# The rows of U and of V gathered by two transfers instead of one, in an 8-core decoder trunk

## The chip, the cores and the metric

The kernel runs on 8 cores of one Trainium2 chip, with the same program on each. Every core computes 64 of the 512 tokens and the 128 before them that they need, so that no core waits for another. The time is that of the slowest core, in microseconds of the device.

## What is computed

Two layers on 512 tokens of width 1024 in float32. Layer 0 mixes tokens by differential attention, layer 1 by attention in a window of 128 with sinks; each is followed by a PEER layer and the norms. The PEER layer is what matters here: for each token and each of 8 heads it picks 16 of 16,384 experts, reads the row of each in `u_emb` and in `v_emb`, and sums V's rows with weights that come from the dot products with U's rows.

```python
def peer(x, w_query, sub_keys, u_emb, v_emb):
...
        top_s, pos = lax.top_k(cand, K)
        eidx = jnp.take_along_axis(cidx, pos, axis=-1)
        g = jax.nn.softmax(top_s, axis=-1)
        u = u_emb[eidx]
        hval = jax.nn.gelu(jnp.einsum('thkd,td->thk', u, xb, preferred_element_type=jnp.float32), approximate=False)
        w = (g * hval).astype(xb.dtype)
        return jnp.einsum('thk,thkd->td', w, v_emb[eidx])
```

## The kernel before

The first 196 us hold the projections of layer 0 and the first of its attention. Then comes the expert stage, which fills the rest. It has 8 blocks m of 32 tokens (6 of layer 0, on a core's 192 tokens, and 2 of layer 1, on its own 64) and 32 steps k in a block. The 128 partitions are 32 tokens times 4 heads, so a step handles one expert of each of these pairs, and 32 steps are 2 heads a quarter (`hh`) times 16 experts. `s` counts the steps through all blocks, 0 to 255.

A step goes through four engines:

- POOL issues one indirect transfer (L518). It reads 128 indices from `eidx` and brings for each partition one row of 8 KB from `pk_uv`, where U's row of 1024 numbers and V's row lie side by side, into slot `s % RING` of `ring`. `RING` is 5. The issue waits until the sum that used the slot is done (`pv_done`), and at k = 0 and 16 for the indices of the next half block (`idx_ready`).
- DVE waits for the landing (`got`) and makes the dot (L1253): U's half of the slot times `xrep`, the token's x, summed over the row into `h`. In the code it is `dot`.
- ACT (`weigh`) takes the GELU (L1026) and multiplies by the gate into `diag` (L1030), a 128 x 32 matrix that is zero off the token's column.
- PE (`sum_experts`, L702) multiplies `diag` with V's half of the slot into `accA`, 4 matmuls for 4 quarters of the columns (of 2 records each in the trace, as a float32 matmul runs in two passes), and counts `pv_done`.

Between the steps each engine runs stages of other work in a fixed order that `plan` writes out: the attention of the next tokens, the norms, the queries and the routing (`route`), which finds the indices of block m + 1 while block m's experts are gathered. An engine takes its instructions in this order and waits where the next one is not ready. SP loads weights by plain transfers on queue q1; the gathers run on queue q0, and both use the same 16 DMA engines. `ew_scratch`, `ew_top` and the like are tiles of the routing, `cb` and `accB` are PSUM tiles of the other stages.

## Time and profile before

| | us |
|---|---|
| median of 3 runs | 1100.75 (1097.72 to 1108.13) |
| the profiled execution, its own time | 1100.03 |
| its span (first to last instruction, core 0) | 1098.2 |
| spans of cores 0 to 7 | 1098.2, 1089.2, 1087.1, 1094.0, 1079.3, 1093.5, 1094.1, 1079.5 |
| first issue of a gather, on POOL | 195.97 |
| busy: PE, DVE, ACT, POOL | 552.7, 657.0, 433.4, 296.0 |

The profiled execution's time is 1.8 us over its span, which is what lies around the instructions. Busy time is the union of an engine's instructions, so 657.0 of 1098.2 us for DVE; none of the compute engines is busy for more than 60% of the span, while queue q0 alone takes 71.0% of the 16 DMA engines' time. Times in the views count from the start of the span of core 0, the slowest.

### The profile page before, as it was taken

The numbers are of one execution on the slowest core, as the hardware profiler recorded it, in microseconds if no ns is written. First come the engines' busy times: TensorE is split into PE (matmuls) and PEld (weight loads), VectorE is DVE, ScalarE is ACT, GpSimd is POOL, SyncE is SP. The second block draws the span as 40 slices with busy tenths as digits, with TensorE's granted clock in tenths as the row PEclk, the third lists the DMA queues.
The fourth block names the chain that finished last, engine by engine and source line by source line (L and its number), as shares of the span: only waits on it lengthen the run. The fifth ranks groups of instructions, "written<-read, shape, count | busy, mean of one in ns | idle before, by whom it ended". The sixth has DMA issues, their size and how long they took to land.

```text
span 1098.2 us, 13655 instructions; the slowest of 8 cores (1079.3 to 1098.2 us)
## 1 busy us (share of the span) xinstructions
PE 552.7 (50%) x4994; PEld 269.5 (25%) x4994; DVE 657.0 (60%) x1584; ACT 433.4 (39%) x1020; POOL 296.0 (27%) x263
## 2 busy tenths in 40 slices
PE   4968984254544545554434123373467445743332
PEld 3856752011211212211211000030233123310000
DVE  3737214748568678788368024875555776578344
ACT  3836215236624545447414112142343434343222
POOL 0000000323223333233323114334433323243441
PEclk9988986566666656666656655575576656665555
DMA  7573420799977999998998999999997999799994
GB/s 211 164 216 130 155 95 1 233 337 325 331 226 268 321 325 319 341 323 300 339 343 312 324 344 341 342 323 343 340 348 268 323 327 334 268 328 337 338 343 191
DMA packets 45042, 312.33 MB, mean 284 GB/s; under 512 B 5416, under 2 KB 6312, under 8 KB 11440
## 3 DMA queue, kind: packets, MB, share of 16 engines
q0 software_dynamic: 36864, 268.45, 71.0%
q1 hardware_dynamic: 8112, 43.02, 12.4%
q8 instruction: 39, 0.64, 0.2%
q14 instruction: 27, 0.22, 0.1%
HBM read 311.19 MB, written 0.26 MB: 284 GB/s over the span
## 4 chain that ended last, share of the span: by engine, by line
DMA 33%; DVE 29%; PE 22%; ACT 10%; issue 5%; SPq 0%; POOL 0%; DVEq 0%; POOLq 0%; ACTq 0%
DMA ring<-in_pk_uv,ew_eidx 29%; DVE ring L1253 10%; PE accA L702 6%; DMA da_w<-in_da_w 4%; PE cb L631 2%; ACT ew_by_token L1058 2%; ACT ew_gelu L1026 2%; ACT ew_diag L1030 1%; PE accB L656 1%; DVE ew_stats L1321 1%; PE cb L823 1%; PE cb L834 1%; DVE da_nmax L1288 1%; DVE cb L1283 1%; DVE da_whl L1261 1%
## 5 line engine op out<-in xcount | busy, mean ns | idle before, releaser
L518 POOL DMA_INDIRECT ring<-in_pk_uv,ew_eidx x256 | 295.2, 1153 | 780.3 <-PE accA L702 567.0
L702 PE MATMUL accA<-ring,ew_diag 128*32 128x256 f32 x2048 | 246.2, 572 | 473.5 <-ACT ew_diag L1030 472.2
L1253 DVE SCALAR_TENSOR_TENSOR ring<-ring,ew_xrep 128x1024 f32<-128x1024 f32 x256 | 310.2, 1223 | 241.2 <-DMA ring<-in_pk_uv,ew_eidx 239.3
L1026 ACT ACTIVATE ew_gelu<-sel,ew_h 128x32 f32<-128x32 f32 x256 | 81.8, 320 | 443.4 <-DVE ring L1253 439.8
L702 PEld LDWEIGHTS accA<-ring,ew_diag 128*32 128x32 f32 x2048 | 53.5, 134 | 635.9 <-ACT ew_diag L1030 586.9
L1030 ACT ACTIVATE ew_diag<-ew_gelu,ew_gates 128x32 f32<-128x32 f32 x256 | 82.3, 321 | 9.2
L1261 DVE TENSOR_TENSOR da_whl<-da_w,da_whl 128x1024 fp32r<-128x1024 f32 x24 | 29.3, 1222 | 38.9 <-ACT da_whl L901 38.8
L901 ACT ACTIVATE da_whl<-da_w 128x1024 fp32r<-128x1024 f32 x24 | 25.4, 1059 | 35.9 <-DMA da_w<-in_da_w 35.5
L1058 ACT ACTIVATE ew_by_token<-cb 32x256 f32<-32x256 f32 x48 | 18.0, 375 | 48.6 <-PE cb L631 22.0
L1026 ACT ACT_TABLE_LOAD x27 | 34.6, 1283 | 0.5
L631 PE MATMUL cb<-da_wo,da_oT 128*32 128x256 f32 x384 | 33.1, 519 | 0.6 <-ACT da_oT L962 0.6
L555 PE MATMUL accA<-da_xh,da_whl 128*128 128x512 f32 (+1 forms) x64 | 23.0, 359 | 15.2 <-DVE da_xl L1432 15.0
L656 PE MATMUL accB<-ew_wq,ew_xTb 128*32 128x256 f32 x384 | 27.9, 442 | 0.0
L555 PE MATMUL accB<-da_xh,da_whl 128*128 128x512 f32 (+1 forms) x64 | 22.5, 351 | 8.8 <-DVE da_whl L1261 8.8
L1315 DVE SCALAR_TENSOR_TENSOR ew_xB<-ew_xB,ew_by_token 32x1024 f32<-32x1024 f32 x8 | 9.7, 1213 | 23.8 <-ACT ew_by_token L1058 23.8
L557 PE MATMUL accB<-da_xh,da_whl 128*128 128x512 f32 (+1 forms) x64 | 22.4, 350 | 0.0
L556 PE MATMUL accB<-da_xl,da_whl 128*128 128x512 f32 (+1 forms) x64 | 22.4, 350 | 0.0
L556 PE MATMUL accA<-da_xl,da_whl 128*128 128x512 f32 (+1 forms) x64 | 22.3, 349 | 0.0
L557 PE MATMUL accA<-da_xh,da_whl 128*128 128x512 f32 (+1 forms) x64 | 22.2, 347 | 0.0
L927 ACT ACTIVATE da_E<-cb,da_nmax 128x512 f32<-128x512 f32 (+1 forms) x24 | 15.4, 647 | 14.2 <-DVE da_nmax L1289 14.1
L1253 DVE DVE_READ_ACCUMULATOR ring<-ring,ew_xrep 128x1 f32 x256 | 21.0, 82 | 0.0
L631 PEld LDWEIGHTS cb<-da_wo,da_oT 128*32 128x32 f32 x384 | 16.5, 152 | 17.8 <-issue 14.0
(212 smaller groups left out, 992.3 us busy)
## 6 DMA issues: line engine op xcount, KB each, us to landing
da_w<-in_da_w SPq DMA_DIRECT2D x24, 512.0 KB, 4.2
ew_sw_w<-in_sw_w SPq DMA_DIRECT2D x1, 5120.0 KB, 23.0
da_wo<-in_da_w_o SPq DMA_DIRECT2D x1, 4096.0 KB, 18.9
ring<-in_pk_uv,ew_eidx POOLq DMA_INDIRECT x256
ew_wo<-in_sw_w_o SPq DMA_DIRECT2D x1, 4096.0 KB, 39.4
ew_wq<-in_pk_wq SPq DMA_DIRECT2D x1, 4096.0 KB, 46.1
ew_wq<-in_pk_wq SPq DMA_DIRECT2D x1, 3072.0 KB, 13.3
da_x_stage<-in_x_t SPq DMA_DIRECT2D x4, 512.0 KB, 9.7
```

What stands on the lines that cost most here:

```text
L518: pool.indirect_dma_start(out=ring[s % RING], out_offset=None, in_=a[f"pk_uv{int(m >= BLOCKS0)}"], in_offset=bass.IndirectOffsetOnAxis(ap= ...
L555: pe.matmul(part, whl[:, slot, 0, cols], xh[:, c, toks], start=(c == 0), stop=False)
L556: pe.matmul(part, whl[:, slot, 0, cols], xl[:, c, toks], start=False, stop=False)
L557: last = pe.matmul(part, whl[:, slot, 1, cols], xh[:, c, toks], start=False, stop=(c == C - 1))
L631: last = pe.matmul(cb[quad, 3, 2 * P:4 * P], oT0[:, c], wo[:, c, cols], start=(c == 0), stop=(c == HEADS - 1))
L656: last = pe.matmul(accB[quad, 1, 0:D // QUARTERS], xTb[:, c], wq[:, c, cols], start=(c == 0), stop=(c == C - 1))
L702: pe.matmul(accA[quad, m % 2, 0:D // QUARTERS], diag[:, s % 4], ring[s % RING][:, D:][:, cols], start=(k == 0), stop=(k == STEPS - 1)).the ...
L1026: act.activation(spread[:, s % 4], sel[:], ACT.Gelu, scale=h[:, m % 2, at]).then_inc(gelu_done, 1)
L1030: act.activation(diag[:, s % 4], spread[:, s % 4], ACT.Copy, scale=gates[:, m % 2].rearrange("p a b -> p (a b)")[:, at]).then_inc(diag_rea ...
L1058: last = act.activation(by_token[part, cols], bank[quad, 0:D // QUARTERS], ACT.Copy)
L1253: dve.scalar_tensor_tensor(out=u, in0=u, scalar=1.0, in1=xrep[:, b], op0=ALU.mult, op1=ALU.mult, accum_out=h[:, b, k:k + 1]).then_inc(dot_ ...
L1261: dve.tensor_tensor(whl[:, g % SLOTS, 1], w[:, g % W_RING], whl[:, g % SLOTS, 0].bitcast(F32), ALU.subtract).then_inc(wl_ready, 1)
```

## The change

The host now hands over U's and V's tables apart (`pk_u`, `pk_v`) instead of one table with both rows side by side. POOL issues two indirect transfers for a step, each of 128 rows of 4 KB with the same indices: U's into the first half of the slot and V's behind it into the second. Each has its own semaphores. The dot waits for `got_u` alone. The sum, which waited only for `diag_ready`, now waits for `got_v` too. The place in the routing that makes sure that old indices are no longer read waits for both.

```diff
--- before.py
+++ after.py
@@ -231,7 +231,8 @@
         QCOLS = [slice(q * (D // QUARTERS), (q + 1) * (D // QUARTERS)) for q in range(QUARTERS)]
 
 
-        got = [sem(f"got{n}") for n in range(RING)]
+        got_u = [sem(f"got_u{n}") for n in range(RING)]
+        got_v = [sem(f"got_v{n}") for n in range(RING)]
         xrep_ready = sem("xrep_ready")
         dot_done, gelu_done, diag_ready, pv_done, joined = (sem(n) for n in (
             "dot_done", "gelu_done", "diag_ready", "pv_done", "joined"))
@@ -516,9 +517,13 @@
                     if s >= RING:
                         pool.wait_ge(pv_done, sums_done(s - RING + 1))
                     pool.indirect_dma_start(
-                        out=ring[s % RING], out_offset=None, in_=a[f"pk_uv{int(m >= BLOCKS0)}"],
+                        out=ring[s % RING][:, 0:D], out_offset=None, in_=a[f"pk_u{int(m >= BLOCKS0)}"],
                         in_offset=bass.IndirectOffsetOnAxis(ap=eidx[:, m % 2, k:k + 1], axis=0)
-                    ).then_inc(got[s % RING], 16)
+                    ).then_inc(got_u[s % RING], 16)
+                    pool.indirect_dma_start(
+                        out=ring[s % RING][:, D:2 * D], out_offset=None, in_=a[f"pk_v{int(m >= BLOCKS0)}"],
+                        in_offset=bass.IndirectOffsetOnAxis(ap=eidx[:, m % 2, k:k + 1], axis=0)
+                    ).then_inc(got_v[s % RING], 16)
 
         @block.tensor
         def _(pe):
@@ -698,6 +703,7 @@
                 if k == 0 and m >= 2:
                     pe.wait_ge(joined, m - 1)
                 pe.wait_ge(diag_ready, s + 1)
+                pe.wait_ge(got_v[s % RING], 16 * (s // RING + 1))
                 for quad, cols in zip(QUAD, QCOLS):
                     pe.matmul(accA[quad, m % 2, 0:D // QUARTERS], diag[:, s % 4],
                               ring[s % RING][:, D:][:, cols], start=(k == 0), stop=(k == STEPS - 1)
@@ -1226,7 +1232,8 @@
 
                         for n in range(RING):
                             uses = len([s for s in range(last_gather(m - 2)) if s % RING == n])
-                            dve.wait_ge(got[n], 16 * uses)
+                            dve.wait_ge(got_u[n], 16 * uses)
+                            dve.wait_ge(got_v[n], 16 * uses)
                     dve.tensor_copy(eidx[:, b, ks], eidf[:]).then_inc(idx_ready, 1)
                 else:
                     if m >= 2:
@@ -1249,7 +1256,7 @@
                     if m >= 2:
                         dve.wait_ge(gelu_done, last_gather(m - 2))
                 u = ring[s % RING][:, 0:D]
-                dve.wait_ge(got[s % RING], 16 * (s // RING + 1))
+                dve.wait_ge(got_u[s % RING], 16 * (s // RING + 1))
                 dve.scalar_tensor_tensor(out=u, in0=u, scalar=1.0, in1=xrep[:, b], op0=ALU.mult, op1=ALU.mult,
                                          accum_out=h[:, b, k:k + 1]).then_inc(dot_done, 1)
 
@@ -1493,7 +1500,7 @@
     a["pk_keys"] = pk_sub_keys.transpose(0, 2, 4, 1, 3).reshape(DEPTH, P, PH, NK)
 
     for layer in range(DEPTH):
-        a[f"pk_uv{layer}"] = np.concatenate([pk_u[layer], pk_v[layer]], axis=1)
+        a[f"pk_u{layer}"], a[f"pk_v{layer}"] = pk_u[layer], pk_v[layer]
 
     w, b = sw_w_qkv[0], sw_b_qkv[0]
     heads = [8 * pair + 4 * r + h for pair in range(2) for h in range(4) for r in range(2)]
```

On POOL at the start of the expert stage, before; `in_pk_uv` is the table in memory, 128x2048 the shape that lands in `ring`:

```order
L518 DMA ring<-in_pk_uv,ew_eidx 128x2048 [waits ew_tile_done,ew_idx_ready]
L518 DMA ring<-in_pk_uv,ew_eidx 128x2048 x4
L518 DMA ring<-in_pk_uv,ew_eidx 128x2048 [waits ew_pv_done] x11
L518 DMA ring<-in_pk_uv,ew_eidx 128x2048 [waits ew_pv_done,ew_idx_ready]
L518 DMA ring<-in_pk_uv,ew_eidx 128x2048 [waits ew_pv_done] x15
```

The same place now, from the fifth issue for U on (the first of these waits for `idx_ready` and `tile_done` as before, and four pairs stand ahead of this one):

```order
L519 DMA ring<-in_pk_u,ew_eidx 128x1024
L523 DMA ring<-in_pk_v,ew_eidx 128x1024
L519 DMA ring<-in_pk_u,ew_eidx 128x1024 [waits ew_pv_done]
L523 DMA ring<-in_pk_v,ew_eidx 128x1024
L519 DMA ring<-in_pk_u,ew_eidx 128x1024 [waits ew_pv_done]
```

Each issue has become two, U's ahead of V's, and only U's has a wait; V's is queued right behind it.

On PE, the sums of steps 0 and 1 of the first block, before:

```order
L702 MATMUL accA<-ring,ew_diag 32x256 [waits ew_diag_ready,ew_v_out]
L702 MATMUL accA<-ring,ew_diag 32x256 x3
L702 MATMUL accA<-ring,ew_diag 32x256 [waits ew_diag_ready]
L702 MATMUL accA<-ring,ew_diag 32x256 x3
L598 MATMUL cb<-ident,da_E 128x128 [waits ew_et0_out,ew_a_ready]
```

The same place now:

```order
L708 MATMUL accA<-ring,ew_diag 32x256 [waits ew_got_v0,ew_diag_ready,ew_v_out]
L708 MATMUL accA<-ring,ew_diag 32x256 x3
L708 MATMUL accA<-ring,ew_diag 32x256 [waits ew_got_v1,ew_diag_ready]
L708 MATMUL accA<-ring,ew_diag 32x256 x3
L603 MATMUL cb<-ident,da_E 128x128 [waits ew_et0_out,ew_a_ready]
```

Nothing has moved on PE; the first matmul of each sum also waits for V's landing in its slot (`got_v0`, `got_v1`), and what stands behind it, as the transposes of the attention's exponentials (L598), waits with it.

## Rows read from the trace of the kernel before

**Rows 1.** The page: the span of all cores, and DMA's share in 40 slices.

```profile
span 1098.2 us, 13655 instructions; the slowest of 8 cores (1079.3 to 1098.2 us)
...
DMA  7573420799977999998998999999997999799994
```

**Rows 2.** The chain that ended last, the page's part 4, by engine.

```profile
DMA 33%; DVE 29%; PE 22%; ACT 10%; issue 5%; SPq 0%; POOL 0%; DVEq 0%; POOLq 0%; ACTq 0%
DMA ring<-in_pk_uv,ew_eidx 29%; DVE ring L1253 10%; PE accA L702 6%; DMA da_w<-in_da_w 4%; PE cb L631 2%; ACT ew_by_token L1058 2%; ACT ew_gelu L1026 2%; ACT ew_diag L1030 1%; PE accB L656 1%; DVE ew_stats L1321 1%; PE cb L823 1%; PE cb L834 1%; DVE da_nmax L1288 1%; DVE cb L1283 1%; DVE da_whl L1261 1%
```

**Rows 3.** DMA, 694 to 714 us: packets, MB, share of 16 engines.

```profile
DMA packets 929, 6.78 MB, mean 339 GB/s; under 512 B 101, under 2 KB 101, under 8 KB 101
...
q0 software_dynamic: 928, 6.78, 98.6%
```

**Rows 4.** DMA, 1076 to 1084 us.

```profile
DMA packets 457, 3.28 MB, mean 410 GB/s; under 512 B 57, under 2 KB 57, under 8 KB 57
...
q0 software_dynamic: 457, 3.28, 97.2%
```

**Rows 5.** Windows: busy us of each engine, TensorE clock, DMA share, GB/s.

```profile
core 0: us, PE busy (x) PEld busy (x) DVE busy (x) ACT busy (x) POOL busy (x), PEclk, DMA share, GB/s
301.00:311.00 10.00, 4.02 (x26) 0.97 (x26) 7.14 (x25) 2.47 (x9) 3.55 (x3) 0.50 0.14 31
338.00:347.00 9.00, 1.34 (x12) 0.40 (x16) 8.59 (x21) 6.18 (x11) 1.46 (x2) 0.50 0.43 137
...
434.00:437.00 3.00, 3.00 (x48) 1.75 (x44) 2.86 (x4) 1.06 (x5) 1.83 (x2) 0.75 0.68 180
...
505.00:509.00 4.00, 1.74 (x16) 0.55 (x16) 3.71 (x6) 2.67 (x7) 1.21 (x2) 0.50 0.33 88
...
934.00:940.00 6.00, 5.20 (x42) 1.56 (x45) 5.05 (x9) 2.20 (x7) 2.02 (x2) 0.50 0.46 167
...
963.00:967.00 4.00, 1.99 (x36) 0.92 (x28) 1.23 (x2) 2.86 (x9) 2.08 (x3) 1.00 0.72 211
```

**Rows 6.** Timeline, 1037.5 to 1041.5 us: start, length, engine, [idle before it].

```profile
1037.97 1.23 DVE L1253 SCALAR_TENSOR_TENSOR ring<-ring,ew_xrep 128x1024 f32<-128x1024 f32 x1 [1.86 <-DMA ring<-in_pk_uv,ew_eidx]
1038.34 1.67 POOL L518 DMA_INDIRECT ring<-in_pk_uv,ew_eidx  x1 [1.43 <-PE accA L702]
...
1039.97 1.08 PE L702 MATMUL accA<-ring,ew_diag 128*32 128x256 f32 x8 [2.01 <-ACT ew_diag L1030]
1040.81 1.23 DVE L1253 SCALAR_TENSOR_TENSOR ring<-ring,ew_xrep 128x1024 f32<-128x1024 f32 x1 [1.61 <-DMA ring<-in_pk_uv,ew_eidx]
1041.43 1.42 POOL L518 DMA_INDIRECT ring<-in_pk_uv,ew_eidx  x1 [1.43 <-PE accA L702]
```

**Rows 7.** Timeline, 195.9 to 209 us: the first gathers and the first dot.

```profile
195.97 1.09 POOL L518 DMA_INDIRECT ring<-in_pk_uv,ew_eidx  x1 [194.40 <-DVE ew_eidx L1230]
...
197.37 0.93 POOL L518 DMA_INDIRECT ring<-in_pk_uv,ew_eidx  x1 [0.30 <-issue]
...
203.76 1.22 DVE L1253 SCALAR_TENSOR_TENSOR ring<-ring,ew_xrep 128x1024 f32<-128x1024 f32 x1 [4.54 <-DMA ring<-in_pk_uv,ew_eidx]
```

**Rows 8.** Timeline, 1085 to 1088.4 us: the last dot and the last sum.

```profile
1085.25 1.23 DVE L1253 SCALAR_TENSOR_TENSOR ring<-ring,ew_xrep 128x1024 f32<-128x1024 f32 x1 [1.20 <-DMA ring<-in_pk_uv,ew_eidx]
...
1087.25 1.08 PE L702 MATMUL accA<-ring,ew_diag 128*32 128x256 f32 x8 [1.35 <-ACT ew_diag L1030]
```

**Rows 9.** DMA, 144 to 147 us, with no gathers.

```profile
q1 hardware_dynamic: 63, 0.19, 15.9%
```

**Rows 10.** DMA, 688 to 694 us: the keys' load beside gathers.

```profile
q0 software_dynamic: 215, 1.56, 72.8%
q1 hardware_dynamic: 144, 0.52, 24.8%
```

**Rows 11.** Waits of DVE, 245 to 1098 us: total, times, longest.

```profile
DVE ring L1253 <- DMA ring<-in_pk_uv,ew_eidx: 224.3, 105, 16.9
```

**Rows 12.** The page's part 5: all issues, busy us and mean ns.

```profile
L518 POOL DMA_INDIRECT ring<-in_pk_uv,ew_eidx x256 | 295.2, 1153 | 780.3 <-PE accA L702 567.0
```

## The prediction

> **What bounds the kernel now.** I read the page first. Its first line gives the span, and the line of slices on DMA shows a first fifth with gaps (the dense projections) and then, from slice 8 on, shares of 9 and 10 tenths, with a 6 or a 7 here and there [rows 1]. The chain of waits gives 29% of the span to the gathers (DMA ring<-in_pk_uv) and only 10% to the dot on DVE [rows 2]. So the expert stage, from 196 us to the end, is for the most part a stream of 256 gathers of 1 MB each, and the question is what a step costs while the stream is full, and how often it is not full.
>
> Full stream: in 20 us queue q0 moved 6.78 MB, which is 828 rows of 8 KB or 6.47 gathers, so 3.09 us each. With 98.6% of 16 engines a row took 0.380 us [rows 3]. At the very end of the kernel, where other cores have ended or are about to (spans from 1079.3 us [rows 1]), the same queue moved 3.28 MB in 8 us: 2.56 us a gather, 0.310 us a row, at a share of 97.2% [rows 4]. So the engines are not at their own pace in the full stream. Some 0.07 us of each row is waiting, for what looks like something that the cores share.
>
> Not full: between 301 and 967 us there are 15 places of 3 to 10 us in which the share of the DMA engines falls to 0.14 to 0.72; six of them stand in [rows 5], the last one is 963 to 967. One minus the share, times the length, is 8.6 us for the first, 5.1 for the second, and 37.0 us for all 15. DVE is busy for 3.71 of 4 us in one and 8.59 of 9 in another, or PE is (3.00 of 3, 5.20 of 6): the routing, the attention and the norms, which stand between the dots in the engines' orders, held up the dots or the sums for longer than the five slots of the ring could cover, and the queue ran dry.
>
> **How a slot goes round.** In the full stream [rows 6] a dot starts as its gather lands (1037.97), takes 1.23, the GELU and the diagonal on ACT follow, and the sum starts at 1039.97, 2.00 us after the landing; POOL starts the slot's next gather at 1041.43, 3.46 us after it. The very first gather, with an empty queue, started on POOL at 195.97 and its dot at 203.76: 7.79 us, of which a transfer at the engines' own pace is 2.56 [rows 7]. Together 11.2 us; five slots at 3.09 are 15.4. So an engine can be late by about 4 us before the DMA engines starve.
>
> **Part 1: the dot waits for U alone.** U's 0.5 MB is ahead of V's in the queue, so in the full stream it lands half a pitch, 1.5 us, before V. V lands when the whole row does now. The diagonal is then ready at 2.00 - 1.5 = 0.5 us after V's landing, the sum starts there and not at 2.00, and everything that stands behind a dot or a sum on DVE, ACT and PE starts 1.5 us earlier against the stream. In the full stream this is worth nothing: the queue has transfers waiting either way, and 3.09 us is the pace. It pays where the stream ran dry: each hold-up begins 1.5 us earlier, so the gap is shorter by 1.5 us or by all of it. Of the 15 gaps I leave out two (834 to 838, 943 to 947), as PE's hold-up of the gap just before goes on there with no full stream in between. Eight of the 13 others lost more than 1.5 and count 1.5; five were shorter and count whole, 0.96 (434), 1.12 (963) and three between 1.14 and 1.17 [rows 5]. Sum: **-17.6 us**. Bounds: 0 (if the hold-ups do not begin at dots that waited for a landing) and -20. The end of the kernel gains on its own: the last dot starts at 1085.25 and its sum at 1087.25 [rows 8]; U would land half of 2.56 sooner: **-1.3 us**.
>
> **Part 2: twice as many rows.** 65,536 rows of 4 KB take the place of 32,768 of 8 KB. The traffic's bytes stay. Three rows bound the price. A 4 KB row with nearly nothing beside it took 0.161 us (15.9% of 16 engines over 3 us, 46 rows [rows 9]); two are 0.322 against 0.310, 0.012 more, times 8 rows an engine and 256: +25 us if nothing absorbs it. If the shared limit of the full stream absorbs it, as the 0.07 us of waiting per row could several times over, 0. The nearest row is the load of the keys, 128 rows of 4 KB amid the full stream: 0.185 us each, and 0.366 for the gathers' rows beside them [rows 10]. Two are 0.370, so 0.004 x 8 x 256 = **+8 us**, which I take.
>
> The Trainium skill (DMA: Bandwidth & Descriptors, Bandwidth) says that with both cores of a memory domain streaming each gets about half of it, some 358 GB/s. The trace agrees in kind, with 339 GB/s in the full stream and 410 at the end [rows 3, 4], and by that rule the +8 would be 0.
>
> **Part 3: POOL issues two gathers a step.** An issue takes 0.93 us with 0.30 between two (197.37 [rows 7]), so 2.5 us a step against a pace of 3.09. But an issue that starts while a dot runs lasts longer: 1.67 us from 1038.34, under a dot that ends at 1039.20, so it ended 0.81 after the dot [rows 6]. The mean of all is 1.153 [rows 12]. Step by step in the full stream: U's issue, held by the dot, ends at 1040.01; V's starts at 1040.31, before the next dot (1040.81), and ends by 1041.25; the next U starts at 1041.55 and not at 1041.43, and is held until the dot's end at 1042.04 anyway. So at most one of the two is held, and both fit into a step. Behind POOL's issue only other issues are queued. After a gap, V's rows come 1.24 us after U's, about as long as U's transfer of 1.28 us, and a dot, which runs for 1.3 of 3.09 us, may hold V's issue for the 0.73 us more that the issue under a dot took: 13 gaps x 0.42 x 0.73 = **+4.0 us**; bounds 0 and 13 x 1.24 = 16 us.
>
> The Trainium skill (DMA: Bandwidth & Descriptors, Rules for kernel authors) asks for 1 MiB or more per DMA and for small transfers to be joined, which speaks against this change. Here a gather has 5.2 us around its transfer (7.79 - 2.56) and still one lands every 3.09 us, so what surrounds a transfer is overlapped five deep; the rule's price appears here only as the two costs above.
>
> **Part 4: the waits.** PE now waits for V ahead of each sum. It is ready 0.5 us before the diagonal in the full stream, so this wait ends second to it and costs nothing; what is queued behind it on PE are the routing's and attention's matmuls, which then start earlier than now, not later. The check of `got_u` and `got_v` in the routing looks at gathers of two blocks ago: nothing. The weight loads from SP take turns with the gathers' rows; with halved rows they take a larger part and end sooner. The bytes are the same and the queue stays full, so 0.
>
> **Sum.** -17.6 - 1.3 + 8 + 4.0 = -6.9 us on the profiled execution's 1100.03 us, so 1093.1. The median of the runs shown is 1100.75, 0.7 above: 1093.8. Between the gaps the share is 0.98 or 0.99 [rows 3, 4], and I give the longer slack 2 us of that: **1092**. That is 0.8% faster, less than the 1% that a measurement of this kernel can tell from no change.
>
> **Rivals.** (a) The shared limit absorbs the rows: 8 goes to 0, and POOL's 4.0 may too: -15 to -19 us, 1082 to 1086. For it: the 0.07 us of waiting in each row. Against it: the keys' rows.
> (b) Slower by POOL: it decides if both issues of a step are held, or if the held one leaves too little room. With one held it needs 1.67 + 0.30 + 0.94 + 0.30 = 3.21 us, 0.12 over the pace; DVE waited for a landing 105 times [rows 11], so +13 us, 1114; with both held 3.94, +89 us, 1190. Against it: the step worked out above, in which a hold ends with the dot however late the issue came. For it: the routing phases add other DVE work that may hold an issue, which the mean of 1.153 [rows 12] does not separate.
> (c) Slower by the rows: the full +25 instead of 8: +10 us, 1110, or more if the memory gives less to 4 KB pieces.
> (d) It does not shorten the gaps: 8 + 4.0 - 1.3 = +10.7, 1111; with the rows absorbed, 1103. For it: in 934 to 940 us PE, not the landings, is the hold-up.
> The Trainium skill (SBUF — State Buffer, SBUF: two separate sides) tells of a DVE operation that keeps GpSimd from writing descriptors; the trace shows such holding [rows 6], but of the start of an issue only. If every issue had to wait through a whole dot, (b) with 1190 would be the outcome.
>
> **Chances.** Forecast 0.40 (1084 to 1100; 0.15 of it over 1% faster), (a) 0.27, (b) 0.12, (c) and (d) 0.18 (half of it within 1%), a rest of 0.03 within 1% or slower. So faster by over 1% 0.42, within 1% 0.36, slower by over 1% 0.22. Range: 1074 at the low end (a, with some of the small losses), 1116 at the high end, which takes in (c), (d) and the cheap form of (b).
>
> **What would show it.** In the profile after: POOL busy near 256 x (1.6 + 0.95) = 650 us; dots whose start is ahead of V's landing; sums that wait for ACT's diagonal and seldom for V's gather; POOL to next issue about 2 us after a landing of V; the first gap still over 7 us and the short ones (434, 899, 963) gone; rows of 4 KB at 0.185 to 0.190 us in the full stream. It is wrong if PE waits for V in the full stream, if the mean of an issue rises well over 1.3 us, or if the full stream falls below 339 GB/s.

## The result, and the profile after

The change is slower. The changed kernel took **1183.38 us** (median of 10, 1179.98 to 1191.85), the kernel before 1102.08 (10 runs, 1097.72 to 1114.77) beside it on the same chip: ratio 1.0749, 95% interval 1.0718 to 1.078. The forecast was 1092, with a range of 1074 to 1116. Medians of a kernel's time are over all its executions, ratios and the medians of single cores over the fast ones, without those in a slower state that some executions fall into, so the two can differ by a few us.

The page of the profiled execution after (1192.04 us), as far as it answers to [rows 1, 2, 12]: the span, the slices on DMA and the queue, the chain that ended last, and three groups of instructions (line, engine, operation, count, busy us, mean ns, idle time before them).

```profile
span 1190.2 us, 14172 instructions; the slowest of 8 cores (1122.3 to 1190.2 us)
...
DMA  7664403999889999999999999989998998888995
...
q0 software_dynamic: 73728, 268.47, 73.2%
...
DMA 34%; PE 22%; DVE 16%; POOL 9%; ACT 9%; issue 8%; another core or an unknown queue 2%; SPq 0%; DVEq 0%; POOLq 0%; ACTq 0%
...
L519 POOL DMA_INDIRECT ring<-in_pk_u,ew_eidx x256 | 290.8, 1136 | 523.5 <-PE accA L708 258.9
...
L1260 DVE SCALAR_TENSOR_TENSOR ring<-ring,ew_xrep 128x1024 f32<-128x1024 f32 x256 | 311.1, 1225 | 303.9 <-DMA ring<-in_pk_u,ew_eidx 284.3
L523 POOL DMA_INDIRECT ring<-in_pk_v,ew_eidx x256 | 275.8, 1077 | 78.6 <-issue 78.6
```

The slices are as full as before and the span is 92 us longer: the same bytes pass in queue q0, but slowly. POOL, which had 0% of the chain in [rows 2], has 9% of it, and DVE 16% where it had 29%. In [rows 1] the eight cores lay within 19 us, 1079.3 to 1098.2; now they fall into groups. Spans of the cores and of the two dies (cores 0 to 3 and 4 to 7) after:

```profile
core 0: 1190.2 us, clock 0.628
core 1: 1182.4 us, clock 0.633
core 2: 1142.3 us, clock 0.635
...
core 4: 1126.1 us, clock 0.636
...
die 0 (median of its cores): 1168.9 us, clock 0.634
die 1 (median of its cores): 1125.8 us, clock 0.640
```

So three things are to be told apart: something that all cores pay (the median of die 1, 1125.8, is above the slowest core of [rows 1]), something that one die pays, and something that cores 0 and 1 pay beyond it.

Queue q0 from 200 to 300 us (packets, MB, share of 16 engines), core 0 after and then core 4 after:

```profile
q0 software_dynamic: 7134, 25.99, 96.1%
```

```profile
q0 software_dynamic: 8504, 30.97, 97.7%
```

25.99 MB are 6345 rows of 4 KB, so 0.961 x 16 x 100 / 6345 = 0.242 us a row on core 0, and 0.207 on core 4 by the same sum. Two rows of 4 KB thus take 0.485 and 0.413 us, where one of 8 KB took 0.380 [rows 3].

Waits after, core 0, 245 to 1190 us (in total, times, longest):

```profile
DVE ring L1260 <- DMA ring<-in_pk_u,ew_eidx: 265.5, 119, 16.0
POOL ring L519 <- PE accA L708: 249.0, 119, 25.9
...
PE accA L708 <- DMA ring<-in_pk_v,ew_eidx: 130.0, 34, 27.0
```

DVE waits for a landing 119 times instead of 105 [rows 11], and for 265.5 us instead of 224.3, although it waits for half the bytes. PE waits for V's rows 34 times, up to 27 us at once. POOL stands idle before U's issue for 523.5 us, some 194 of them before the first one.

### The profile page after: what moved, and what is told of

The parts are those of the page before. It is cut to its first block, busy times and chain, and to the rows that moved or that the text cites. A ratio compares the mean times of both kernels' runs of the same rounds, so it can differ in the third digit from the quotient of the medians.

```text
span 1190.2 us, 14172 instructions; the slowest of 8 cores (1122.3 to 1190.2 us)
## 1 busy us (share of the span) xinstructions
PE 579.7 (49%) x4994; PEld 282.0 (24%) x4994; DVE 658.0 (55%) x1584; ACT 434.3 (36%) x1020; POOL 567.4 (48%) x519
## 4 chain that ended last, share of the span: by engine, by line
DMA 34%; PE 22%; DVE 16%; POOL 9%; ACT 9%; issue 8%; another core or an unknown queue 2%; SPq 0%; DVEq 0%; POOLq 0%; ACTq 0%
DMA ring<-in_pk_v,ew_eidx 17%; DMA ring<-in_pk_u,ew_eidx 14%; PE accA L708 6%; POOL ring L519 6%; DVE ring L1260 4%; DMA da_w<-in_da_w 3%; POOL ring L523 3%; PE accB L661 2%; PE cb L636 2%; ACT ew_gelu L1032 1%; ACT ew_by_token L1064 1%; PE cb L829 1%; ACT L1032 1%; ACT ew_diag L1036 1%
## 5 line engine op out<-in xcount | busy, mean ns | idle before, releaser
L519 POOL DMA_INDIRECT ring<-in_pk_u,ew_eidx x256 | 290.8, 1136 | 523.5 <-PE accA L708 258.9
L708 PE MATMUL accA<-ring,ew_diag 128*32 128x256 f32 x2048 | 256.3, 585 | 522.0 <-ACT ew_diag L1036 311.7
L523 POOL DMA_INDIRECT ring<-in_pk_v,ew_eidx x256 | 275.8, 1077 | 78.6 <-issue 78.6
L708 PEld LDWEIGHTS accA<-ring,ew_diag 128*32 128x32 f32 x2048 | 56.1, 135 | 691.4 <-ACT ew_diag L1036 453.7
L636 PE MATMUL cb<-da_wo,da_oT 128*32 128x256 f32 x384 | 35.9, 529 | 2.0 <-issue 1.5
L661 PE MATMUL accB<-ew_wq,ew_xTb 128*32 128x256 f32 x384 | 32.2, 481 | 0.5 <-issue 0.4
L1177 DVE MAX8 ew_top<-ew_sc 128x8 f32<-128x128 f32 x32 | 7.7, 284 | 30.5 <-ACT ew_sc L1007 24.4
```

Source lines behind the costliest of these rows:

```text
L519: pool.indirect_dma_start(out=ring[s % RING][:, 0:D], out_offset=None, in_=a[f"pk_u{int(m >= BLOCKS0)}"], in_offset=bass.IndirectOffsetOnA ...
L523: pool.indirect_dma_start(out=ring[s % RING][:, D:2 * D], out_offset=None, in_=a[f"pk_v{int(m >= BLOCKS0)}"], in_offset=bass.IndirectOffse ...
L636: last = pe.matmul(cb[quad, 3, 2 * P:4 * P], oT0[:, c], wo[:, c, cols], start=(c == 0), stop=(c == HEADS - 1))
L661: last = pe.matmul(accB[quad, 1, 0:D // QUARTERS], xTb[:, c], wq[:, c, cols], start=(c == 0), stop=(c == C - 1))
L708: pe.matmul(accA[quad, m % 2, 0:D // QUARTERS], diag[:, s % 4], ring[s % RING][:, D:][:, cols], start=(k == 0), stop=(k == STEPS - 1)).the ...
```

## The experiments

Each kernel ran beside the kernel before on its own chip, and ratios are against that. The chips differed from batch to batch. The kernel before took 1102.96 in the first, 1105.54 in the second, 1104.37 in the third, 1102.65 in the fourth and 1104.63 in the fifth.

| kernel | us | ratio, 95% interval |
|---|---|---|
| the change | 1183.38 | 1.0749, 1.0718 to 1.078 |
| the change, second chip | 1174.09 | 1.0584, 1.0501 to 1.0667 |
| the change, third chip | 1178.18 | 1.0658, 1.062 to 1.0696 |
| dot waits for both | 1181.01 | 1.0718, 1.0633 to 1.0803 |
| one table, U's and V's rows in pairs | 1153.06; 1156.85 | 1.0435, 1.0362 to 1.0508; 1.0444, 1.0362 to 1.0525 |
| the same, dot waits for both | 1154.74 | 1.0433, 1.0372 to 1.0494 |
| one table, V's rows below U's | 1170.38 | 1.0601, 1.0514 to 1.0688 |
| 2 x 64 rows of 8 KB | 1424.22 | 1.2917, 1.2804 to 1.3031 |
| before + small indirect | 1152.43 | 1.0406, 1.0317 to 1.0494 |
| before + small indirect, off the dot | 1156.15 | 1.0479, 1.039 to 1.0569 |
| before + small plain | 1110.45 | 1.0056, 1.0023 to 1.0088 |
| before + memset | 1103.03 | 0.9989, 0.9957 to 1.0021 |
| before + small indirect, every 2nd step | 1107.95 | 1.0046, 1.0025 to 1.0066 |
| before + small indirect, 3 of 4 steps | 1123.06 | 1.0194, 1.0144 to 1.0244 |
| before + small indirect, first half | 1126.93 | 1.0224, 1.0183 to 1.0264 |
| V by a plain transfer | 1124.05 | 1.019, 1.0137 to 1.0243 |
| the same, dot waits for both | 1130.6 | 1.0269, 1.0225 to 1.0314 |

### First batch: rows, tables, the early dot

The first theories were these. A: the 4 KB rows themselves cost. B: the place of the two tables costs. C: the number of transfers, or POOL's issuing of them, costs. The diffs are against the changed kernel.

**One table, rows in pairs.** The host keeps the old table and views it as rows of 4 KB. U's row of expert e is row 2e, V's is 2e + 1, next to it as before.

```diff
-                        out=ring[s % RING][:, 0:D], out_offset=None, in_=a[f"pk_u{int(m >= BLOCKS0)}"],
+                        out=ring[s % RING][:, 0:D], out_offset=None, in_=a[f"pk_uv{int(m >= BLOCKS0)}"],
...
-                    dve.tensor_copy(eidx[:, b, ks], eidf[:]).then_inc(idx_ready, 1)
+                    own.link(dve.tensor_scalar(eidx[:, b, ks], eidf[:], 2.0, None, ALU.mult))
+                    dve.tensor_scalar(eidx_v[:, b, ks], eidf[:], 2.0, 1.0, ALU.mult, ALU.add).then_inc(idx_ready, 1)
```

> The change as it is, with U's and V's rows side by side in one table again, as before the change: the table is read as rows of 4 KB with indices 2e for U and 2e+1 for V, so the same bytes of memory are read as before, but by two transfers of 4 KB rows. Theory A (the size of the rows is the cost: each 4 KB row takes about 0.202 us on every core, where half of an 8 KB row took 0.190): 1165 to 1185 us, no nearer to before than the change, and rows of 0.197 us and more on all cores. Theory B (where the tables lie is the cost, above all on cores 0 and 1, whose rows took 0.211 and 0.207 us on the mean): cores 0 to 3 come down to the 1115 to 1125 us of cores 4 to 7, and the whole to about 1125. Theory C (POOL and the number of transfers): as the change, 1183.

1153.06, ratio 1.0435. Cores 0 and 1 came down to 1106.2 and 1099.4, while cores 4 to 7, on the other die this time, took 1132 to 1152. So B holds for what cores 0 and 1 pay on top. But one die still stands apart, where A alone would make all cores alike. The four cores of the die that does not stand apart end at 1108.7, 1099.4, 1096.7 and 1092.0 (medians), only 3 to 10 us after the same cores of the kernel before on this chip (1099.0, 1091.0, 1093.7, 1082.5). That is what the whole change costs where neither of the two larger causes acts.

**One table, V's rows below U's** (indices e and e + 16384):

```diff
+                    dve.tensor_scalar(eidx_v[:, b, ks], eidf[:], float(NK * NK), None, ALU.add).then_inc(idx_ready, 1)
```

> The change with one table, V's 16,384 rows stacked below U's, with an index of its own for V (e + 16,384). Theory A: as the change, 1165 to 1185 us. Theory B, if it is the distance of U's row from V's row: as the change, with cores 0 and 1 at 1170 to 1180; if it is that the tables are separate tensors which are placed apart: about 1125. Theory C: 1183.

1170.38, with core 0 at 1174.0 again. It is the distance between the two rows of an expert, not the number of tables, that brings the loss of core 0 back: against the pairs the ratio differs by 0.0166, and the intervals of both together are 0.0113.

**Dot waits for both**, the early dot undone:

```diff
                 dve.wait_ge(got_u[s % RING], 16 * (s // RING + 1))
+                dve.wait_ge(got_v[s % RING], 16 * (s // RING + 1))
```

> The change with one wait more: the dot waits for V's rows as well as for U's, so the two transfers stay and the early dot is gone. If the early dot shortens the gaps in the stream as the prediction has it (17.6 us and 1.3 at the end), this is slower than the change by 15 to 20 us, about 1200. If the early dot is worth nothing, 1183. Theories A, B and C do not differ here: rows and issues are those of the change.

1181.01, ratio 1.0718 with the change at 1.0584 to 1.0749 on three chips. In the time of the slowest core the early start is worth nothing that this run shows; the forecast had 18.9 us for it. The change was not run on this chip, and its own ratios differ by 0.0165, so this run alone could not tell a gain of some 10 us from none.

**Two transfers of 64 rows of 8 KB**, meant to keep the rows long and double the transfers. The second one takes its indices from partitions 0 to 63 too, of the neighbouring step, so this kernel fetches other experts than the reference, in the same number:

```diff
+                    for rows64, landed in zip((slice(0, 64), slice(64, P)), (got, got_b)):
+                        pool.indirect_dma_start(
+                            out=ring[s % RING][rows64], out_offset=None, in_=a[f"pk_uv{int(m >= BLOCKS0)}"],
...
+                        ).then_inc(landed[s % RING], 16)
```

> The kernel before, with each gather made by two transfers of 64 rows of 8 KB, for partitions 0 to 63 and 64 to 127, each with its own semaphore, the dot waiting for both. [...] POOL issues 512 transfers as in the change, with 32,768 rows as before. Theory A (row size): 1100 to 1110 us, rows at 0.380 us. Theory C (the count of transfers or POOL's issues): 1160 to 1190. Theory B: 1100.

1424.22. The test missed its aim, because it brought a cost of its own. Queue q0 of its core 0, 240 to 1060 us:

```profile
q0 software_dynamic: 28853, 189.14, 94.3%
```

189.14 MB are 23,088 rows, so 0.943 x 16 x 820 / 23,088 = 0.536 us a row against 0.380 [rows 3]. The transfers are the bound here, and C stayed open. With 23,088 / 128 = 180 steps in 820 us a step took 4.5 us, so this kernel also issues its two indirect transfers at a lower rate than the change.

### Second batch: a second transfer that does nothing

**Before, plus a small indirect transfer.** The diff is against the kernel before; the dot waits for `got_x` too.

```diff
+                    pool.indirect_dma_start(
+                        out=small[0:16, s % RING], out_offset=None, in_=a[f"pk_small{int(m >= BLOCKS0)}"],
+                        in_offset=bass.IndirectOffsetOnAxis(ap=eidx[0:16, m % 2, k:k + 1], axis=0)
+                    ).then_inc(got_x[s % RING], 16)
```

> The kernel before with its gather of 128 rows of 8 KB as it was, and behind it, each step, a second indirect transfer of 16 rows of 64 bytes that nothing reads; the dot waits for both. So GpSimd issues 512 transfers instead of 256, each step has two completions and its slot waits for two, and the bytes are nearly those of before. Theory A (the rows of 4 KB are what costs): 8 KB rows stay near 0.38 us, the DMA engines' queue time grows by about 256 short rows each (an estimate of 10 to 20 us if one costs 0.04 to 0.08 us), and the time is 1100 to 1125. Theory C (the number of transfers, GpSimd's issuing or the two completions per step are what costs): most of the change's 80 us comes back with 4 KB rows absent, 1150 to 1190.

1152.43, ratio 1.0406, which speaks for theory C. A transfer of 1 KB per step that nobody reads costs 47 us, with all gathers still 8 KB rows, and it costs them on one die:

```profile
die 0 (median of its cores): 1099.1 us, clock 0.643
die 1 (median of its cores): 1141.6 us, clock 0.641
```

**Pairs, dot waits for both**, beside **pairs again** and **the change again**, all on this chip:

> The kernel with one table of interleaved 4 KB rows and two transfers per step, with the early dot undone (the dot waits for U and V). Beside the same kernel with the early dot on the same chip it prices the early start of the dot without the effect of where the tables lie. If the dot's early start is worth what the prediction took (about 18 us of gaps), this kernel is 15 to 20 us slower than that one, about 1170 where that one had 1153. If it is worth nothing in the slowest core, both agree within 5 us.

> The kernel with one table of interleaved 4 KB rows (index 2e for U, 2e+1 for V), two transfers per step, dot waits for U alone, a second time and on the same chip as the change itself. Theory B (where the tables lie slows cores 0 and 1): 25 to 35 us faster than the change itself in the same batch, with cores 0 and 1 no longer the slowest. Theory A alone: within 5 us of the change. The idle time of the DMA engines on one die is expected again; on which die is open.

> The change itself, on the same chip as its variants, so that these are compared without a change of chip. Expected 1183, 1.07 times the kernel before. Cores 0 and 1 the slowest if the placement of the tables is the cause; if the idle of the DMA engines belongs to a die of the chip, the die that shows it here is the one that shows it in the other kernels of this batch; if it belongs to the kernel, it is cores 2 and 3 as in the first profile of the change.

1154.74, 1156.85 and 1174.09. The first two differ by 0.0011, with 0.0101 for both intervals: where the slowed die sets the end, the early dot gives nothing that these runs resolve, and they would resolve 11 us. The change is 17 us above the pairs, 0.0140 with 0.0116 for both intervals: theory B's part, as in the first batch, though the forecast for this run was 25 to 35. The slow die was cores 4 to 7 in all four kernels.

The 17 us are what shows at the end, not what the distance of the rows costs. From the change to the pairs the median of core 0 falls from 1170.1 to 1114.6, that of core 1 from 1146.8 to 1100.0, those of cores 2 and 3 by 26 and 24 us, and those of cores 4 to 7 by 11 to 15. Core 0 gains most, but then the slowed die ends last, at 1154.8 for core 7.

### Third batch: what in that second transfer costs

The kernel before was profiled beside them and showed no die apart (1082.8 to 1100.5 us):

> The kernel before, for its profile on the same chip as the next three. If the idle time of the DMA engines on one die comes with the chip, one die shows it here too; if it comes with 512 transfers, all eight cores lie between 1080 and 1105 us and no engine's chain of waits has more than a few waits for nothing that the profile shows.

In the place of the small indirect transfer, **a memset** by POOL of the same 16 x 64 bytes, and then **a plain transfer** from fixed addresses; the semaphore and the dot's second wait stay in both:

```diff
+                    pool.memset(small[0:16, s % RING], 0.0).then_inc(got_x[s % RING], 16)
```

```diff
+                    pool.dma_start(small[0:16, s % RING], a[f"pk_small{int(m >= BLOCKS0)}"][16 * s % 8192:16 * s % 8192 + 16]
+                                   ).then_inc(got_x[s % RING], 16)
```

> As the kernel with a second transfer of 16 rows of 64 bytes, but in place of that transfer GpSimd writes the same 16 x 64 bytes itself (a memset) and gives the same semaphore its 16. GpSimd's instruction, the semaphore and the dot's second wait stay; the transfer with its 16 completions is gone. Theory C1 (software-issued transfers, their descriptors and completions slow one die): back to the time before, 1100 to 1110, all cores alike. Theory C2 (more instructions, semaphores or waits slow the die's engines): 1140 to 1155 with one die at 1125 to 1150, as with the transfer.

> As the kernel with a second transfer of 16 rows of 64 bytes, but the second transfer is a plain one at addresses known beforehand, issued by GpSimd, not an indirect one. If any second transfer with completions costs: 1140 to 1155, one die slow. If only the indirect one does: 1100 to 1115.

1103.03 and 1110.45. The instruction, the semaphore and the second wait cost nothing, and a plain transfer in the same queue, with as many rows of 64 bytes, costs 6 us. Then **the small indirect transfer taken off the dot's path**: nothing waits for it but its own slot's next use.

```diff
-                dve.wait_ge(got_x[s % RING], 16 * (s // RING + 1))
...
+                    if s >= RING:
+                        pool.wait_ge(got_x[s % RING], 16 * (s // RING))
```

> As the kernel with a second indirect transfer of 16 rows of 64 bytes, but the dot no longer waits for it; GpSimd waits for it only before it uses its slot again, five steps later. If the price lies in the second completion that the dot waits for: 1100 to 1115. If it lies in the transfer being there at all: 1140 to 1155 with one die slow.

1156.15: the same price, though no engine but POOL waits for this transfer, and POOL only five steps later. It is not the dot's wait; it is that a second *indirect* transfer runs in every step. One difference stays beside the kind of transfer: the plain one reads 16 rows that lie together, the indirect one 16 that lie apart. No run has an indirect transfer of neighbouring rows. On this chip the slow die was the other one:

```profile
die 0 (median of its cores): 1142.7 us, clock 0.641
die 1 (median of its cores): 1099.3 us, clock 0.640
```

With the plain transfer in its place:

```profile
die 0 (median of its cores): 1096.5 us, clock 0.647
die 1 (median of its cores): 1098.1 us, clock 0.645
```

The traces also show where the slowed die loses its time. In the kernel with the small transfer of the second batch, core 7, waits from 245 us on:

```profile
POOL ring L521 <- remote: 47.5, 28, 2.8
ACT ew_by_token L1065 <- remote: 35.6, 7, 7.6
```

"Remote" says that no event on this core explains the start. Core 0 of the same execution has no such row. The same core 7, timeline, 289 to 294 us:

```profile
289.75 1.08 PE L709 MATMUL accA<-ring,ew_diag 128*32 128x256 f32 x8
290.20 0.84 POOL L525 DMA_INDIRECT ew_fill<-in_pk_small,ew_eidx  x1 [0.27 <-issue]
...
293.08 0.95 POOL L521 DMA_INDIRECT ring<-in_pk_uv,ew_eidx  x1 [2.03 <-remote]
```

The issue at 293.08 waits only for the sum that used its slot, the one at 289.75, which is recorded as done at 290.83; POOL is free at 291.04 and still starts 2.03 us later, where it needed 0.38 after a sum in [rows 6]. A "remote" row for POOL's gather stands on all four cores of the slowed die in every kernel with two indirect transfers in each step of 3 us, with 11 to 48 us a core (17.6 to 76.7 in the fourth batch's profile of the change). On the other die it is never more than one wait of 0.5 us, and it is absent on all cores of the kernel before and of the kernels with a memset or with a plain transfer. In the kernel with two transfers of 64 rows, whose steps take 4.5 us, it is at most 1.7 us.

### Fourth batch: the change with V by a plain transfer

```diff
-                    pool.indirect_dma_start(
-                        out=ring[s % RING][:, D:2 * D], out_offset=None, in_=a[f"pk_v{int(m >= BLOCKS0)}"],
-                        in_offset=bass.IndirectOffsetOnAxis(ap=eidx[:, m % 2, k:k + 1], axis=0)
+                    pool.dma_start(
+                        ring[s % RING][:, D:2 * D],
+                        a[f"pk_v{int(m >= BLOCKS0)}"][P * (37 * s % NK):P * (37 * s % NK) + P]
```

> The change with V's 128 rows of 4 KB fetched by a plain transfer of 128 neighbouring rows in place of the indirect one (so the sums are over other rows of V; bytes, row size, two transfers per step and both waits are those of the change). 256 indirect transfers are left instead of 512. If the number of indirect transfers is what slows one die: no die stands apart, and the time is 1105 to 1125, which is the price of 4 KB rows on cores that are not slowed. If it is the 4 KB rows or any second transfer of that size: 1150 to 1175.

> As the kernel with V by a plain transfer, but the dot waits for V too, so the only thing undone is the dot's early start. If the early dot is worth the 18.9 us of the prediction, this is 15 to 20 us slower than that kernel; if it is worth nothing, within 5 us.

> The change itself on the same chip as the kernels of this batch, as the measure for them: 1170 to 1190, and the die whose engines stand idle more here is the one that does in the kernel with 384 indirect transfers, if that has one.

1124.05, 1130.6 and, for the change itself on this chip, 1178.18. With one indirect transfer per step, 54 of its 76 us are gone, on both dies. Two things changed at once, though: V's rows are also other ones than the reference's, and are read in order instead of scattered far from U's. So both larger causes are gone in this kernel. The two kernels with V by a plain transfer also price the rest: with the dot waiting for both, 4 KB rows and two transfers cost 28 us (1130.6 against 1102.65); the early dot gives 6.5 of that back by the medians and 8.7 by the ratios (0.0079, with 0.0069 for both intervals, so just resolved).

Where the 6.5 come from shows at the first routing gap, core 0, windows in the columns of [rows 5]. V plain, early dot:

```profile
295.00:300.00 5.00, 1.08 (x8) 0.20 (x8) 4.79 (x15) 0.64 (x2) 0.00 (x0) 0.50 0.65 223
300.00:305.00 5.00, 2.54 (x18) 0.77 (x18) 3.55 (x15) 1.83 (x7) 2.74 (x3) 0.50 0.13 43
305.00:310.00 5.00, 1.20 (x12) 0.40 (x12) 2.85 (x14) 0.64 (x2) 4.18 (x6) 0.50 1.01 318
```

V plain, dot waits for both:

```profile
305.00:310.00 5.00, 1.08 (x8) 0.20 (x8) 4.79 (x18) 2.50 (x5) 0.00 (x0) 0.50 0.72 296
310.00:315.00 5.00, 2.15 (x17) 0.46 (x17) 4.69 (x16) 0.80 (x4) 0.00 (x0) 0.50 0.00 0
315.00:320.00 5.00, 1.88 (x12) 0.51 (x10) 1.84 (x8) 1.08 (x4) 4.28 (x5) 0.50 0.50 88
```

The gap loses (0.35 + 0.87) x 5 = 6.1 us with the early dot and (0.28 + 1.00 + 0.50) x 5 = 8.9 without, where the kernel before lost 8.6 [rows 5]. So the mechanism that the prediction described is there, and this gap gets 2.8 us shorter.

What a row of 4 KB costs over the stage, queue q0 from 240 to 1060 us. The change, core 0:

```profile
q0 software_dynamic: 60693, 221.00, 88.0%
```

The change, core 4:

```profile
q0 software_dynamic: 65176, 237.32, 89.9%
```

V by a plain transfer, core 0:

```profile
q0 software_dynamic: 66079, 240.62, 90.2%
```

By share x 16 x 820 / rows these are 0.214, 0.204 and 0.201 us; the pairs on core 0 (240.65 MB, 90.2%) have 0.201 too. Two rows of 0.201 against one of 0.380 [rows 3] are 0.022 more, times 8 rows an engine and 256 steps: 45 us of every DMA engine's time. The time grew by 28, the second transfer included, so at least some 17 of it must have fallen into stretches in which the engines would have stood idle anyway (an estimate). On core 0 of the change 0.428 - 0.380 makes 98 us.

### Fourth and fifth batch: how many indirect transfers

Back to the kernel before with small indirect transfers that nothing waits for, but not in every step (`if s % 2 == 0`, `if s < 128`, `if s % 4 != 3`):

> The kernel before with a second indirect transfer of 16 rows of 64 bytes in every other step alone: 384 indirect transfers instead of 512. If the price grows with their number: about half of the 45 to 50 us, 1120 to 1132, on one die. If it needs a number that is passed somewhere between: 1103 to 1110, or 1145 to 1155.

> The kernel before with a second indirect transfer of 16 rows of 64 bytes in the first 128 steps, none in the last 128: 384 indirect transfers, as in the kernel with one in every other step, which took 5 us more, but two per step while they last. If the total number decides: 1103 to 1112 again. If their rate decides (two per step): half of the 45 to 50 us, 1120 to 1130, on one die, and lost in the first half.

> As before, but with the small indirect transfer in three of four steps: 448 in all. If the price sets in at a bound between 384 and 512: either 1103 to 1115 or 1140 to 1155. If it grows with a curve: 1118 to 1135.

1107.95, 1126.93 and 1123.06. 128 of the small ones in every second step (384 indirect transfers with the gathers) cost 5 us; the same 128 put into the first 128 steps cost 22, about half of the 47 to 52 us for all 256 steps. So the rate decides, not the total. And the price bends: 5, then 18, then 52 us for 1.5, 1.75 and 2 indirect transfers a step, each on another chip. POOL's "remote" row follows it: 0.5 to 10.4 us a core on cores 4 to 7 for 1.5 a step, 9.2 to 19.2 for 1.75. The first-half kernel, core 0 (on the die that is not slowed), in the columns of [rows 5]:

```profile
200.00:600.00 400.00, 189.11 (x2110) 73.31 (x2110) 285.86 (x743) 183.24 (x435) 246.47 (x230) 0.62 0.96 314
700.00:1000.00 300.00, 159.54 (x1450) 68.38 (x1450) 201.79 (x514) 116.36 (x303) 106.05 (x92) 0.61 0.96 323
```

and core 6:

```profile
200.00:600.00 400.00, 195.75 (x2021) 75.35 (x2025) 265.48 (x682) 175.35 (x415) 224.79 (x218) 0.62 0.90 295
700.00:1000.00 300.00, 161.19 (x1482) 69.80 (x1482) 196.08 (x488) 116.89 (x302) 109.95 (x92) 0.61 0.96 324
```

With two indirect transfers a step core 6 moves 295 GB/s against 314, 6.1% less, which over 400 us is 24 us. With one a step both move the same, 323 and 324. The DMA share falls with it, 0.90 against 0.96: the engines of the slow die stand idle more, their rows are not what takes longer. POOL is not busy all the time on either, at 224.79 of 400 us on core 6; what comes late there is the start of its issues, by the rows above.

## Why the prediction was wrong

**The step that failed is Part 3**, "POOL issues two gathers a step". It priced the second indirect transfer as POOL's time, +4.0 us with bounds of 0 and 16. For the length of the issues it was right: means of 1136 and 1077 ns, against the 1.3 us it called wrong, and 567.4 us busy for the 650 it expected. But a second indirect transfer a step costs 47 to 52 us on one die, in a test where only POOL waits for it and POOL is busy for 539.0 of 1143.6 us. The step took an issue to start as soon as the slot is free; on the slowed die many start late, by 2.03 us in the lines above. No row of before has two indirect transfers in a step, and the bounds were drawn from POOL's rows alone, which could not show it. The step also held that only other issues stand behind POOL's; in the profile after, POOL has 9% of the chain that ended last.

**Part 2** (twice the rows, +8, bounds 0 and 25) had the right sign and too small a size. The keys' rows gave 0.185 us [rows 10], but they were few and beside 8 KB rows; with only 4 KB rows in the queue a row takes 0.201. The upper bound came from a row alone [rows 9] and was no bound: it had two rows cost 0.012 more than one, and in the full stream it is 0.022. The figures given there, 0.159 x 16 x 3 us over 46 rows, also make 0.166 us and not 0.161; by that two rows would cost 0.022 more than one, and the bound would have been +45, though 46 rows are few for a third digit. Rows and the second issue together measured +28 us in the time, where Parts 2 and 3 had +12 (and the second issue measured was a plain one, of 572 ns). The mark set for this, the full stream staying at 339 GB/s, was missed at 25.99 MB in 100 us, 260 GB/s. The rule of equal shares that would have made the rows free (the Trainium skill, DMA: Bandwidth & Descriptors, Bandwidth) does not describe this: it gives each core some 358 GB/s. In the same 100 us core 0 moved 260 GB/s and core 4 310, where the full stream of 8 KB rows had 339 [rows 3].

**Distance of the two rows**, not a term at all. The change also parted U's row from V's. Put back next to each other, the slowest core ends 17 us sooner. By itself the distance costs core 0 55 us, core 1 47 and the others 11 to 26, and it leaves core 0 at 1170 in an execution whose slowed die is the other one.

**Part 1** (early dot, -18.9) is real and smaller: -6.5 us with V by a plain transfer (-8.7 by the ratios), and nothing that is resolved where a slowed die ends last. The first gap shrank by 2.8 us on core 0, more than the 1.5 assumed, so the sum failed elsewhere: that all 13 gaps shrink, and that U lands half a pitch ahead, were inferences from one stream of one core. Which of the two failed was not followed gap by gap.

**Part 4** held that PE's wait for V costs nothing, since V lands 0.5 us ahead of the diagonal. PE waited for V 34 times, 130.0 us. In the kernel with V by a plain transfer it still waited, 11 times and 62.8 us.

**The rivals.** (b) named 1190, close to what came, by another mechanism: both issues of a step held by the dot. POOL's 523.5 us of idle time speak against that, and so does the small transfer, whose price stays when the dot no longer waits for it. (c) said "or more if the memory gives less to 4 KB pieces"; that is part of it. The rule to join transfers (the Trainium skill, DMA: Bandwidth & Descriptors, Rules for kernel authors) pointed the right way and was set aside on the ground that five gathers overlap. The plain transfer of 1 KB in each step, at 6 us, shows that a transfer's surroundings do overlap here; it is the second indirect one per step whose price does not.

**The sum as measured**, on the fourth batch's chip: 1102.65; rows of 4 KB and a second, plain transfer +28; early dot -6.5; V's rows scattered and fetched by an indirect transfer +54, together 1178.18. The 54 cannot be split into two terms, since two losses of that size run beside each other on different cores. From the kernel with V by a plain transfer to the change, the median of core 0, whose die is not the slowed one here, goes from 1118.5 to 1175.1, and the last core of the slowed die goes from 1107.3 to 1163.3. By these numbers a cure of the slowed die alone would leave core 0 near 1175 (an estimate), and a cure of the distance alone left the end at 1153 to 1157, in the pairs.

**What stays open.** Why a second indirect transfer per step slows one die, and why that die differs from chip to chip (cores 0 to 3 in the first profile of the change and in the third batch, 4 to 7 in the others). The late starts narrow it down: they are those of POOL after a sum and of ACT after a product of PE, and in the example PE itself pauses for 1.29 us amid 32 matmuls between which the kernel has no wait:

```profile
290.77 1.37 PE L696 MATMUL cb<-ew_keys,ew_qT 64*32 64x128 f32 x5
292.50 0.76 PEld L696 LDWEIGHTS cb<-ew_keys,ew_qT 64*32 64x32 f32 x27 [1.29 <-issue]
```

Whether PE ends later than its modelled ends say, or its signals arrive late, and what an indirect transfer has to do with either, no run shows. An indirect transfer differs from the plain one in what POOL does for it (996 ns an issue against 522), and in the place of its rows. The trace of core 7 holds fewer records of semaphores than that of core 0, so a wait whose row names no releaser may be one whose record is missing, as in this row of core 7, which core 0 has not:

```profile
ACT ew_gelu L1033 <- issue: 61.5, 24, 6.7
```

The late start in the timeline rests on the times of the instructions alone. Nor is it settled why core 0, and core 1 after it, suffer most from rows that lie apart.

## What to carry to other kernels

A gather split in two for an earlier start has three prices here: in rows (0.380 us became 2 x 0.201), in the rate of indirect transfers, and in the distance of what is fetched together. The last two fall on different cores, so curing one of them shows little of what it cost. Price the split by adding one dummy transfer to the kernel you have: it takes one run, and it would have shown 47 to 52 us on the cores of one die before anything was split. When cores of a symmetric program drift apart after a change, compare the dies first; a cause that acts on all cores alike can't explain it.

## What the runs showed of the hardware

- One indirect transfer of 128 rows of 8 KB per 3.1 us step runs at the full stream's 339 GB/s and lets no die stand apart. With a second indirect one of 16 rows of 64 bytes in each step the kernel takes 4.1 to 4.8% longer, by the cores of one die; in every second step 0.5%; with a plain one 0.6%; with a memset 0.
- On the slowed die POOL's issues start late after the sum that they wait for, 11 to 48 us in all on each of its cores; on the other die of the same execution they do not.
- Amid the full stream a row of 4 KB took 0.201 us on core 0 where U's and V's rows lay together or V's were read in order, and 0.214 there (0.242 in the first 100 us) where they lay apart, with 0.204 on core 4.
- An indirect transfer into 64 partitions took 0.536 us a row of 8 KB, against 0.380 into 128 [rows 3]. The Trainium skill (SBUF — State Buffer, Door 1: The DMA port swizzle) says that the rate depends on how many of the 16 ports the partitions reach, and that 64 neighbouring partitions reach half of them. The run agrees in kind: 1.41 times the time a row.
- POOL's indirect issue of 16 rows takes 996 ns, hardly less than one of 128 (1099 in the same kernel); the plain one of 16 rows takes 522.
